# The order of capacities of the eight experts' places in a MoE decoder step

## The diff under test

The list of capacities is put in another order. It has the same members: two of 128, three of 96, three of 64. What follows from the list follows too: which function each place runs, which place an expert of a given rank gets, and the counts that semaphores are compared with.

```diff
-CAPS = (96, 64, 128, 64, 96, 128, 96, 64)
+CAPS = (96, 128, 128, 96, 96, 64, 64, 64)
 SMALL = [j for j in range(NE) if CAPS[j] < P]
 YZERO = (16 + len(SMALL)) * 16
 YPUT = [YZERO]
 for _c in CAPS:
     YPUT.append(YPUT[-1] + 16 * (3 if _c == P else _c // 32))
```

## What the kernel has to compute

```python
def swiglu(x, wg, wu, wd):
    return (jax.nn.silu(x @ wg) * (x @ wu)) @ wd

def moe_ffn(x, w_router, wg, wu, wd):          # wg, wu: (8, 1024, 2816); wd: (8, 2816, 1024)
    xf = x.reshape(B * T, D)
    logits = (xf @ w_router).astype(jnp.float32)
    top_v, top_i = lax.top_k(logits, 2)        # each row goes to 2 of 8 experts
    top_w = jax.nn.softmax(top_v, axis=-1)
    combine = ...                              # (rows, 8): top_w at the chosen experts, else 0
    for e in range(8):
        out = out + combine[:, e:e + 1] * swiglu(xf, wg[e], wu[e], wd[e])
```

## Where the time went without the edit

| what | value |
|---|---|
| time, median of 3 runs | 1782.99 us (1775.86 to 1784.14) |
| the profiled execution: its own time, its span | 1777.38 us, 1775.7 us |
| PE busy (matmuls) | 1640.5 us, 92% |
| ScalarE, VectorE busy | 291.6 us, 392.4 us |
| HBM read, mean rate over the span | 446.33 MB, 274 GB/s |
| expert weights | 3 x 88 transfers of 1024.0 KB |

### Its profile

The page is one execution under the profiler, slowest core; times in us unless marked ns, Lnnn a source line. Parts: engine busy times, 40 slices in busy tenths (PEclk is TensorE's granted clock), DMA queues, the critical chain, the costliest instruction groups (busy, mean ns, idle before and its releaser), DMA issues.

```text
span 1775.7 us, 43131 instructions
## 1 busy us (share of the span) xinstructions
PE 1640.5 (92%) x19130; PEld 1203.0 (68%) x19130; DVE 392.4 (22%) x859; ACT 291.6 (16%) x636; POOL 138.1 (8%) x198
## 2 busy tenths in 40 slices
PE   7989999999999999989895998889997999999982
PEld 5789998777777877666574555489454569755541
DVE  2999012110100203556514000000000000001002
ACT  2310001200000313554402111100010100001011
POOL 0272000300000002023201000000000000000001
PEclk9999999999999998999987999999998999999997
DMA  9666666594484544678766699998999998889995
GB/s 261 175 193 192 192 192 215 192 386 145 142 334 142 143 112 170 235 240 282 244 160 236 228 382 389 394 368 303 364 368 397 386 395 314 340 303 359 394 390 192
DMA packets 275149, 481.76 MB, mean 271 GB/s; under 512 B 33072, under 2 KB 149690, under 8 KB 274584
## 3 DMA queue, kind: packets, MB, share of 16 engines
q1 hardware_dynamic: 245216, 396.72, 64.8%
q0 software_dynamic: 13120, 45.15, 7.4%
q10 hardware_dynamic: 16632, 37.15, 5.5%
HBM read 446.33 MB, written 40.98 MB: 274 GB/s over the span
## 4 chain that ended last, share of the span: by engine, by line
PE 50%; issue 45%; ACT 2%; DVE 2%; DMA 1%; POOL 0%; ACTq 0%; POOLq 0%; DVEq 0%
PE ps L1586 17%; PE ps L1645 9%; PE ps L1759 5%; PE ps L1773 2%; PE ps L1809 2%; PE ps L1951 2%; PE ps L1870 1%; PE ps L1962 1%; PE ps L2018 1%; PE ps L1555 1%; PE ps L1866 1%; ACT arena L976 1%; PE ps L1901 1%; PE ps L1883 1%; ACT arena L985 1%
## 5 line engine op out<-in xcount | busy, mean ns | idle before, releaser
L1586 PE MATMUL ps<-arena 128*128 128x288 f32 x1216 | 300.4, 408 | 0.7 <-DVE arena L1406 0.7
L1586 PEld LDWEIGHTS ps<-arena 128*128 128x128 f32 x1216 | 231.8, 191 | 66.0 <-DVE arena L1406 0.9
L2164 PE MATMUL ps<-arena 128*32 128x256 f32 x4224 | 249.3, 388 | 19.8 <-DMA arena<-in_moe_w_up 18.7
L2164 PEld LDWEIGHTS ps<-arena 128*32 128x32 f32 x4224 | 136.2, 111 | 113.6 <-issue 30.9
L2111 PE MATMUL ps<-arena 128*128 128x128 f32 x1408 | 159.3, 276 | 6.4 <-DMA arena<-in_moe_w_gate 6.4
L2111 PEld LDWEIGHTS ps<-arena 128*128 128x128 f32 x1408 | 158.9, 193 | 7.3 <-issue 7.3
L1645 PE MATMUL ps<-arena 64*64 64x128 f32 x4096 | 159.3, 310 | 4.4 <-issue 4.2
L2198 PE MATMUL ps<-arena 128*32 128x256 f32 x2640 | 149.3, 380 | 13.8 <-DMA arena<-in_moe_w_down 13.8
L1645 PEld LDWEIGHTS ps<-arena 64*64 64x64 f32 x4096 | 154.6, 249 | 8.8 <-issue 8.1
L1503 DVE TENSOR_TENSOR arena<-arena,ps 64x256 f32<-64x256 f32 (+2 forms) x66 | 32.5, 492 | 500.3 <-ACT arena L1049 500.3
L2198 PEld LDWEIGHTS ps<-arena 128*32 128x32 f32 x2640 | 82.8, 109 | 76.0 <-DMA arena<-in_moe_w_down 20.3
(11 more groups left out here) (362 smaller groups left out, 1376.0 us busy)
## 6 DMA issues: line engine op xcount, KB each, us to landing
arena<-in_moe_w_gate SPq DMA_DIRECT2D x88, 1024.0 KB, 13.5
arena<-in_moe_w_up SPq DMA_DIRECT2D x88, 1024.0 KB, 12.5
arena<-in_moe_w_down SPq DMA_DIRECT2D x88, 1024.0 KB, 12.3
arena<-in_cache_kv SPq DMA_DIRECT2D x176, 256.0 KB, 5.5
arena<-in_cache_kv POOLq DMA_DIRECT2D x80, 256.0 KB, 7.4
xg_scratch<-arena POOLq DMA_DIRECT2D x26, 512.0 KB, 21.3
arena<-in_conv_w_pw SPq DMA_DIRECT2D x12, 1024.0 KB, 12.2
arena<-in_ffn_w_gate SPq DMA_DIRECT2D x11, 1024.0 KB, 11.8
```

The lines of the kernel that those rows point to most:

```text
L1586: ins = mm(dst, w[:, k, c * P:(c + 1) * P], rhs[:, k, :], start=(k == 0), stop=(k == KD - 1))
L2164: ins = mm(ps[quarter(j), bk, 0:2 * P], XeT[:, k, quarter(g)], pair[m][k], start=(k == 0), stop=(k == KD - 1), skip_group_check=True)
```

## Timing with the edit

The edit cost 0.85% of the run time.

The changed kernel took 1795.70 us (median, 1794.66 to 1797.38) against 1781.34 us (1775.86 to 1784.14) for the one before in the same comparison: a ratio of 1.0085, 95% interval 1.0058 to 1.0113, so 10 to 20 us slower. That lies inside the forecast range of 1777 to 1803 us; it does not lie within 0.5%, to which the forecast gave the most weight (0.51), but in the case "slower by over 0.5%" (0.39). The profiled execution took 1796.48 us, its span 1794.8 us. PE is busy for 1649.3 us, 9 us more than before, with the same instructions.

The account below looks back on a forecast made before the run. Rooms of 96 were taken as bound by TensorE, rooms of 64 by waits for weights. Light rooms with their followers' losses went from 250.4 to 256.5 us, 6 us slower: 1789 us, 8 times in 10 between 1777 and 1803.

Parts of the forecast that it names:

- the heavy rooms lose nothing: Places of 96 and 128 rows: matmuls and bytes stay the same, so the new order costs them no time.
- those that no longer follow a light room win: Place 4 (96 rows) no longer pays 99.43 against 94.04 us; the 128 in place 2 wins about 1.5 us.
- only the first light room finds the ring filled: Three rooms of 64 in a row: the first takes 85.0 us with a filled ring, the later ones find none.
- The prices of the light rooms: Rooms of 64 in the new order: 85.0, 87.5 and about 84 us, against 85.0, 76.4 and 82.1 before.
- alternation saved little: Old order: the ring holds only 11 MB and heavy rooms feed 33 MB of their own; new order 6 us slower.
- some 67 us of matmuls: Matmul time of a room of 64 rows, with PE busy for 66.5 to 68.5 us in places 1, 3, 7.
- The way to the other side: Place 5, first light room: eight slots landed at its start bring it to 76.4 us; kernel 3 us faster, 1780 us.

## Review

### Why the prediction was right in its mechanism and short in its size

**The main cause.** Each expert has a place with room for 128, 96 or 64 rows, and all experts' weights come through one ring of 11 slots of 1 MB. The three rooms of 64 rows now run one behind the other with nothing between them that could catch up on their weights. A place needs 35.7 MB of transfers, 91.5 us at the 390 GB/s that were measured, but a room of 64 has 64.8 us of matmuls. In the order of before two of the three were followed or preceded by a room of 128, whose 117.7 us of matmuls leave 26 us of DMA time over; in the new order both rooms of 128 come at the start, where the ring fills up: in the second of them the transfers stop wholly for some 6 us, and SyncE waits up to 13.6 us for a slot. The light rooms took 85.0, 76.4 and 79.2 us before and 81.4, 91.5 and 88.8 after, 21.1 us more; the other five places together became 7.0 us shorter. Three things show it. With half of the weight bytes from place 1 on, the two orders took 1730.4 and 1728.2 us, with 713.6 and 713.1 us for the eight places: no difference of order is left. With one light room parted from the other two by a room of 128 the kernel lost only 0.19% on the one before (an interval that reaches from 0.9999 to 1.0038), by a room of 96 still 0.79%, against 0.85% of the change. And in the traces 2.1 MB added to each of two places cost 0 us in each where those places had 128 rows, and 6.6 and 5.4 us where they had 64; the medians of these two kernels, 1798.3 and 1804.5 us, go the same way.

**That the heavy rooms lose nothing, and those that no longer follow a light room win.** Right: every place of 96 and 128 rows after the first took 94.0 or 117.7 us. The room of 96 that stood behind a light one had taken 99.4 us, the room of 128 behind one 119.4. That is 7.1 us won, as forecast (6.9).

**That only the first light room finds the ring filled.** Right: in the first of the row TensorE first waits for weights 19 us after its start, in the second and third with their very first matmuls (3.5 us) and again some 7 us later.

**The prices of the light rooms: the step that was mis-sized.** The forecast was 85.0, 87.5 and about 84 us against 243.5 us for the three before; measured 81.4, 91.5 and 88.8 against 240.6.
- The second, fed from an empty ring, was priced at 22 x 2.71 + 11 x 2.53 = 87.5 us from the waits for the weights alone, and took 91.5. The terms had been read in two steady stretches, and the steady stretches kept these paces (10.8 us for four slots of gate and up, 2.55 us for one of down). What was left out lies between them. A place moves more than its 34.6 MB of weights: the DMA view counts 0.79 MB on the queue that loads and stores the experts' rows and 0.15 MB of instructions, 0.94 MB or 2.4 us at 390 GB/s. And the last two gate and up transfers, in runs of 1 KB, move at 327 to 355 GB/s in the slices where they should fall, some 1 us more by an estimate from those rates. Both parts are read from the trace and were not tested by themselves.
- The last was forecast at about 84 us and took 88.8, 4.8 us more. It is fed at the same pace as the second: the last down weights are waited for until 86.8 us after its first matmul (86.1 in the second), and it is over 1.9 us later, when 32 more matmuls have run.
- The first was put at the 85.0 us of the former place 1, which was followed by a room of 128. That room cannot begin before the second gate transfer is there, and idled 6.4 us; a room of 96 or 64 begins with the first gate and up transfers, idles 3.5 us, and waits again later. The first of the row took 81.4, 3.6 us less than forecast.
- The last place of before was taken as ending at 1750.6 us, where it ended at 1747.7, 2.9 us too much on the side of before, which made the forecast difference smaller.

Together: 4.0 + 4.8 - 3.6 + 2.9 = 8 us, which turns the forecast 6 into the measured 14. The miss would have been 12 us but for the first light room, where an error went the other way: that is luck. The prediction's remark that alternation saved little, since a heavy room must feed 33 MB of its own, does not hold: alternation was worth 14 us, since a room of 128 needs 91.5 us for its transfers and has 117.7 us, and what is left over is of use only where a light room has just emptied the ring or comes next. The "some 67 us of matmuls" of a light room were also too many, as they were read where it waits: with half the weight bytes, where nothing waits, they take 64.7 to 64.9 us. The sum did not use them.

**The way to the other side**, in which the first light room would have come down to the 76.4 us of the former place 3, did not come about; the runs that show it have a room of 128 ahead of it. With a room of 96 ahead and no room of 128 behind it, as here, the light room took 81.4 to 82.9 us in this kernel and where a 96 was put between light ones; with a 128 ahead it took 76.4 us, both before the change and in the kernel with a room of 128 between the light ones.

### What to carry to other kernels

When stages bound by compute and stages bound by transfers share one prefetch ring, write a ledger by stage: transfer time minus compute time, with the ring's depth as the most that can be carried over. Order the stages so that each large surplus stands right behind or ahead of a deficit, and do not count on all of it: here 26 us of surplus ahead of a light room shortened it by 15 us. A surplus that meets a full ring is lost: its mark is a transfer rate that falls toward zero while the engine is busy and the issuing queue waits for slots. Price a starved stage by all bytes that its DMA view counts, not by the gaps between the waits of one tensor.

### What the runs showed of the hardware

- A core that runs alone kept up 390 GB/s over a whole place of 91 us, with some 387 GB/s in most slices of the gate and up transfers (runs of 2 KB), some 400 to 416 in the down transfers (runs of 4 KB), and 327 to 355 in the three slices between them, where the two of 1 KB runs should fall. The Trainium skill's page "HBM Reference", section "Specifications (TRN2)", says that a core streaming alone measures well above its share of about 358 GB/s, near 425 GB/s; the first half agrees, and the 425 was not kept up by these transfers: no whole place shown here has more than 393 GB/s, and 426 stands in a single slice of 2.9 us of place 1.
- Behind a wait for weights the matmuls can run at a lower clock, and the loss can hide in the next wait. The timeline of PE in places 5 and 6 of the changed kernel: a wait in the down products, the wait at the start of place 6, and two waits of equal length inside it:

```profile
1568.14 1.93 PE L2198 MATMUL ps<-arena 128*32 128x256 f32 x32 [0.62 <-DMA arena<-in_moe_w_down]
...
1586.47 3.44 PE L2164 MATMUL ps<-arena 128*32 128x256 f32 x32 [3.49 <-DMA arena<-in_moe_w_up]
...
1604.95 1.93 PE L2164 MATMUL ps<-arena 128*32 128x256 f32 x32 [2.43 <-DMA arena<-in_moe_w_up]
...
1637.31 3.62 PE L2164 MATMUL ps<-arena 128*32 128x256 f32 x32 [2.44 <-DMA arena<-in_moe_w_up]
```

After 0.62 us of idling 32 matmuls take 1.93 us; after 3.49 us of it 32 of the same shape take 3.44. Behind the two waits of 2.4 us they take 1.93 us once and 3.62 us once, so the length of the wait alone does not decide it. The mean granted clock of that place is 0.93, between the levels of 2.4 GHz (1.00) and 1.2 GHz, and PE's busy time in a starved light room rises from 64.7 to 73.1 us. The Trainium skill's page "TensorE: Matmul & The Clock Gate", section "HAM oscillation — how this bites in real kernels", describes waits for DMA after which matmuls run at the lower clock; the trace agrees, but not for every wait. That this costs nothing in a starved place is argued and not tested: its transfers never pause at 390 GB/s, so faster matmuls would only wait longer. A room of 96 behind a starved one grows by 5 to 7 us, and PE's busy time there by 3 to 4 of them (from 94.0 to 97.8 us before the change and 97.3 us where a 96 was put between light rooms).
